# Stick-breaking attention on pairs of neighbouring keys

### Which function is being tuned?

```python
z = jnp.einsum("bhqd,bhkd->bhqk", qb, kb).astype(jnp.float32) * scale
mask = s_pos < t_pos
log_1m_beta = jnp.where(mask, -jax.nn.softplus(z), 0.0)
log_beta = -jax.nn.softplus(-z)
log_a = log_beta + lax.cumsum(log_1m_beta, axis=3, reverse=True) - log_1m_beta
a = jnp.where(mask, jnp.exp(log_a), 0.0)
outs.append(jnp.einsum("bhqk,bhkd->bhqd", a.astype(vb.dtype), vb))
```

### What does the change do?

Keys are now handled in units of 256. The two tiles of a unit do not hold keys 0 to 127 and 128 to 255, but the even and the odd keys; the keys are put in that order when they are written to `kT`, and the values by a strided read of the weights' operand `hT1`. For an even key with exponential a and the odd key behind it with b, the two logarithms are taken together, since (1 + a)(1 + b) = 1 + (a + b(1 + a)). VectorE computes b(1 + a) in place of b, and adds a; one logarithm, one product with `tri` (and with `upper`) and one second exponential E serve both keys; one product with E, broadcast over the two tiles, gives both weights. The clamp falls from 2.35e17 to 3.58e9. On the diagonal the units are 512 or 256 queries wide, where tiles had 512, 384, 256 and 128, and the mask is 256 columns wide. There are two buffers each of `ee` (now a whole unit), `mm` and `sp`, and one of `ff`, where there were three of `ee` and two each of `sp` and `ff`; `mm` and `sp` lie at the same addresses. Of panel 1, keys and values (projection tiles 4 to 15) are computed among the attention steps of panel 0. At the start TensorE waits for one of the three constant loads and ScalarE's wait for the parameters is moved behind the first norm.

```diff
-def slot(i, n):
+def unit(i, u):
     J = i % 4
-    p, r = divmod(n, 4 * (J + 1))
-    kt = 4 * J + 3 - r
-    return p, kt, max(kt - 4 * J, 0) * 128, r == 0, kt == 0
+    p, r = divmod(u, 2 * (J + 1))
+    kb = 2 * J + 1 - r
+    return p, kb, max(kb - 2 * J, 0) * 256, r == 0, kb == 0
...
         add("sa", i, n)
+        if n % 2:
+            add("mu", i, n)
+            add("cl", i, n)
         for f in fill:
             add(*f)
-        add("mu", i, n)
...
+        elif 6 <= n < 18:
+            add("inb", 1, n - 2)
+            add("ev", 1, n - 2)
...
# TensorE
+                    if par == 1 and u >= 1:
+                        e.wait_ge(sm["ln"], g)
+                        for h in range(2):
+                            ins = e.matmul(ps[:, 2 + h, c0:512], lhsT=tri, rhs=sp[(g - 1) % 2][:, h, c0:512],
+                                           start=first, stop=last, skip_group_check=True)
...
-                                ins = e.matmul(ps[:, h, c0:c0 + 128], lhsT=maskq, rhs=ident, start=False, stop=True,
+                                ins = e.matmul(ps[:, h, c0:c0 + 256], lhsT=ident, rhs=maskk[par], start=False, stop=True,
...
+                        for t in range(2):
+                            for h in range(2):
+                                ins = e.matmul(ps[64 * h:64 * h + 64, 4, c0:512],
+                                               lhsT=v[:, 2 * kb + t, 64 * hd:64 * hd + 64],
+                                               rhs=ee[(g - 2) % 2][:, t, h, c0:512], start=first and t == 0,
+                                               stop=last and t == 1, skip_group_check=True)
+                        if not last:
+                            e.wait_ge(sm["e2"], g - 1)
+                            for h in range(2):
+                                ins = e.matmul(ps[:, 2 + h, c0:512], lhsT=upper, rhs=sp[(g - 2) % 2][:, h, c0:512],
+                                               start=False, stop=False, skip_group_check=True)
...
# ScalarE
+                    if par == 1 and u >= 1:
+                        e.activation(out=ff[:, :, c0:512], in_=ps[:, 2:4, c0:512], func=AF.Exp,
+                                     scale=-1.0).then_inc(sm["e2"], 1)
+                    if n < NSLOT[i]:
+                        e.activation(out=ee[g % 2][:, par, :, c0:512], in_=ps[:, 0:2, c0:512],
+                                     func=AF.Exp).then_inc(sm["e1"], 1)
+                    if par == 0 and 1 <= u <= NSLOT[i] // 2:
+                        e.wait_ge(sm["mp"], g)
+                        e.activation(out=sp[(g - 1) % 2][:, :, c0:512], in_=mm[(g - 1) % 2][:, :, c0:512], func=AF.Ln,
+                                     bias=1.0).then_inc(sm["ln"], 1)
...
# VectorE
+                elif k == "cl":
+                        e.tensor_scalar_min(out=ee[g % 2][:, :, :, c0:512], in0=ee[g % 2][:, :, :, c0:512],
+                                            scalar1=CLAMP).then_inc(sm["cp"], 1)
+                        e.scalar_tensor_tensor(out=od, in0=ev, scalar=1.0, in1=od, op0=ALU.add,
+                                               op1=ALU.mult).then_inc(sm["uu"], 1)
+                        e.tensor_tensor(out=mm[g % 2][:, :, c0:512], in0=ev, in1=od, op=ALU.add).then_inc(sm["mp"], 1)
...
+                        e.tensor_tensor(out=ee[g % 2][:, :, :, c0:512], in0=ee[g % 2][:, :, :, c0:512],
+                                        in1=ff[:, None, :, c0:512].broadcast_to([128, 2, 2, 512 - c0]),
                                         op=ALU.mult).then_inc(sm["mu"], 1)
```

More of the change, by code:

```diff
@@ L46 @@
 SBASE = [sum(NSLOT[:i]) for i in range(9)]
-def slot(i, n):
+UBASE = [n // 2 for n in SBASE]
+def unit(i, u):
     J = i % 4
-    p, r = divmod(n, 4 * (J + 1))
-    kt = 4 * J + 3 - r
-    return p, kt, max(kt - 4 * J, 0) * 128, r == 0, kt == 0
+    p, r = divmod(u, 2 * (J + 1))
+    kb = 2 * J + 1 - r
+    return p, kb, max(kb - 2 * J, 0) * 256, r == 0, kb == 0
 DN_ORDER = [(0, 0), (0, 1), (1, 0), (1, 1), (0, 2), (0, 3), (1, 2), (1, 3)] + [(m, p) for m in range(2, 8) for p in range(4)]
 DN_POS = {mp: n + 1 for n, mp in enumerate(DN_ORDER)}
+INB_ORDER = [list(range(16)) for i in range(8)]
+INB_ORDER[1] = list(range(4, 16)) + list(range(4))
+INB_POS = [{g: n + 1 for n, g in enumerate(o)} for o in INB_ORDER]
 def rests(g):
-    i = max(j for j in range(8) if SBASE[j] <= max(g, 0))
-    return g - 4 * i - (g - SBASE[i]) // (4 * (i % 4 + 1))
+    if g <= 0:
+        return 0
+    i = max(j for j in range(8) if UBASE[j] <= g)
+    return g - 4 * i - (g - UBASE[i]) // (2 * (i % 4 + 1))
 def make_steps():
@@ L75, in slot_steps @@
         add("sa", i, n)
+        if n % 2:
+            add("mu", i, n)
+            add("cl", i, n)
         for f in fill:
             add(*f)
-        add("mu", i, n)
-        if n >= 2 and slot(i, n - 2)[4]:
-            add("ao", i, slot(i, n - 2)[0])
+        if n % 2 == 0 and n >= 4 and unit(i, n // 2 - 2)[4]:
+            add("ao", i, unit(i, n // 2 - 2)[0])
     def inout(a, o, f):
@@ L155, in inout @@
             add("sgq", a, 1)
-            for k in range(2, 16):
+            for k in ks:
                 add("inb", a, k)
@@ L169, in inout @@
                     add("cv", a, k - 2)
+            if a == 1:
+                for t in range(6, 12):
+                    add("cv", a, t)
     def chain(i):
@@ L236, in window @@
                 todo = todo[1:]
-                add("sb", a, done_s)
                 done_s += 1
-            if a is not None and n in (28, 29):
+            if a is not None and n in (28, 29, 30):
                 slot_steps(a, ns + n - 28)
@@ L263, in make_steps @@
     k = 17
-    for n in range(18):
+    for n in range(19):
         slot_steps(0, n)
         if n < 16:
-            add("sb", 0, n)
             while k < 17 + n + 1 and k < 31:
@@ L270, in make_steps @@
                 k += 1
-        if n < 8:
-            add("n1q", 1, n)
-        elif n == 8:
+        if n < 4:
+            add("n1q", 1, 2 * n)
+            add("n1q", 1, 2 * n + 1)
+        elif n == 4:
             add("n1m", 1)
             add("n1r", 1)
-        elif n < 17:
-            add("n1s", 1, n - 9)
+            for m in range(8):
+                add("n1s", 1, m)
+        elif 6 <= n < 18:
+            add("inb", 1, n - 2)
+            add("ev", 1, n - 2)
     for s in chain(0):
@@ L402 @@
             _age[0] = _age[1] = _n
[L403 to L406, removed]
+        if _k % 2 and _u >= 1:
+            if unit(_i, _u - 1)[3]:
+                BANK_WAIT["su", _i, _u - 1] = [_last[2], _last[3]]
+            _last[2] = _last[3] = ("e2", UBASE[_i] + _u)
             _age[2] = _age[3] = _n
-        if _k >= 2 and slot(_i, _k - 2)[3]:
-            BANK_WAIT["av", _i, _k - 2] = [_last[4]]
-            _last[4] = ("ao", 4 * _i + slot(_i, _k - 2)[0] + 1)
+        if _k % 2 == 0 and _u >= 2 and unit(_i, _u - 2)[3]:
+            BANK_WAIT["av", _i, _u - 2] = [_last[4]]
+            _last[4] = ("ao", 4 * _i + unit(_i, _u - 2)[0] + 1)
             _age[4] = _n
     elif _s[0] in _free_run or _s[0] in ("n1m", "cm", "cvm", "crm", "am", "fm", "up") or (_s[0] == "dn" and _s[3] == 0):
-        _c = min(range(8) if _s[0] in _free_run else (5, 6, 7), key=lambda b: (_age[b], b))
+        _c = min(range(8) if _s[0] in _free_run and not _open else (5, 6, 7), key=lambda b: (_age[b], b))
         _key = _s[:3] if _s[0] in ("ina", "inb", "out", "up", "dn", "mx") else _s[:2]
@@ L468, in build @@
     W = [alloc("W%d" % k, [128, 2048], BF16) for k in range(NRING)]
-    ee = [alloc("e%d" % k, [128, 2, 512], BF16) for k in range(3)]
-    sp = [alloc("sp%d" % k, [128, 2, 512], F16) for k in range(2)]
-    ff = [alloc("f%d" % k, [128, 2, 512], BF16) for k in range(2)]
+    ee = [alloc("e%d" % k, [128, 2, 2, 512], BF16) for k in range(2)]
+    sp_at = off[0]
+    mm = [alloc("mm%d" % k, [128, 2, 512], BF16) for k in range(2)]
+    sp = [alloc("sp%d" % k, [128, 2, 512], F16, at=sp_at + 2048 * k) for k in range(2)]
+    ff = alloc("f", [128, 2, 512], BF16)
     hc = alloc("hc", [128, 2, 542], F32)
@@ L529, in _ @@
                     e.dma_start(out=cb[:, :], in_=cb_d).then_inc(sm["cst"], 16)
[L530 to L533, removed]
+            for l in range(L):
+                e.dma_start(out=pvt[l][:, :], in_=pv_d[l]).then_inc(sm["pv"], 16)
+            e.dma_start(out=ch[:, :], in_=ch_d).then_inc(sm["cs2"], 16)
+            e.dma_start(out=ones32[:, :], in_=cf_d[:, 0:128]).then_inc(sm["cs2"], 16)
             e.dma_start(out=trm[:, :], in_=cf_d[:, 128:256]).then_inc(sm["mk"], 16)
@@ L769, in _ @@
                     n = s[2]
-                    g = SBASE[i] + n
+                    u = n // 2
+                    par = n % 2
+                    g = UBASE[i] + u
+                    if par == 1 and u >= 1:
+                        _, _, c0, first, last = unit(i, u - 1)
+                        if first:
+                            free(("su", i, u - 1))
+                        e.wait_ge(sm["ln"], g)
```

(35 more changed lines are left out.)

113 lines of the change are left out of this document (51 added, 62 removed).

### What does the profiler show before the change?

How to read it: one execution, slowest core, us unless ns; L and a number is a source line. 1 busy time by engine, 2 the same in 40 slices (tenths; PEclk the granted TensorE clock), 3 DMA queues, 4 the chain that set the end, 5 groups by cost and what they waited for, 6 DMA issues and landing times.

```text
span 2376.8 us, 37695 instructions; the slowest of 8 cores (2356.4 to 2376.8 us)
## 1 busy us (share of the span) xinstructions
PE 2021.1 (85%) x9560; PEld 814.6 (34%) x9560; DVE 1573.8 (66%) x2422; ACT 1526.9 (64%) x2189; POOL 472.2 (20%) x497
## 2 busy tenths in 40 slices
PE   2769878988789988799888988899778998889898
PEld 1325332443224422234433533334222342223343
DVE  1757776588644878555886677758875487754583
ACT  1454775557776688894445467665768659889351
POOL 0010341012310023300241022211231101221032
PEclk9769998999899988899999999999998999889899
DMA  8628987744456434366676533344222351112443
GB/s 199 153 54 181 222 170 165 211 124 125 99 138 177 146 98 116 84 165 190 158 168 164 182 107 98 101 139 170 89 68 86 102 195 65 59 37 68 142 142 116
DMA packets 107052, 313.24 MB, mean 132 GB/s; under 512 B 12320, under 2 KB 13344, under 8 KB 106272
## 3 DMA queue, kind: packets, MB, share of 16 engines
q1 hardware_dynamic: 95904, 261.54, 34.2%
q0 software_dynamic: 10944, 49.29, 13.8%
HBM read 318.64 MB, written 66.06 MB: 162 GB/s over the span
## 4 chain that ended last, share of the span: by engine, by line
PE 50%; ACT 20%; DVE 13%; issue 13%; DMA 2%; POOL 1%; ACTq 1%; DVEq 0%; SPq 0%; POOLq 0%
PE ps L870 13%; PE ps L883 8%; PE ps L741 5%; PE ps L851 5%; ACT e L1001 4%; ACT sp L1016 4%; PE ps L730 4%; ACT L900 3%; PE ps L799 3%; ACT f L1007 3%; DVE acc L1234 3%; PE ps L790 2%; DVE e L1202 2%; PE ps L778 2%; DVE f L1211 2%
## 5 line engine op out<-in xcount | busy, mean ns | idle before, releaser
L870 PE MATMUL ps<-hT,W 128*128 128x512 bf16 x2816 | 680.1, 396 | 99.7 <-DVE G L1279 70.6
L870 PEld LDWEIGHTS ps<-hT,W 128*128 128x128 bf16 x2816 | 270.4, 101 | 467.1 <-issue 200.1
L1001 ACT ACTIVATE e<-ps 128x1024 bf16<-128x1024 f32 (+2 forms) x320 | 285.4, 892 | 160.6 <-PE ps L783 83.1
L1016 ACT ACTIVATE sp<-e 128x1024 f16<-128x1024 bf16 (+2 forms) x320 | 297.2, 929 | 141.8 <-DVE e L1202 132.2
L1202 DVE TENSOR_SCALAR e<-e 128x1024 bf16<-128x1024 bf16 (+2 forms) x320 | 171.4, 536 | 297.3 <-ACT e L1001 296.9
L1234 DVE SCALAR_TENSOR_TENSOR acc<-hc,pv,acc 128x512 f32<-128x512 f32 x480 | 365.2, 800 | 0.1
L883 PE MATMUL ps<-actb,W 128*128 128x512 bf16 x1408 | 354.7, 395 | 0.9 <-POOL actb L646 0.9
L1007 ACT ACTIVATE f<-ps 128x1024 bf16<-128x1024 f32 (+2 forms) x320 | 286.1, 894 | 30.6 <-PE ps L799 28.7
L1211 DVE TENSOR_TENSOR f<-e,f 128x1024 bf16<-128x1024 bf16 (+2 forms) x320 | 216.2, 676 | 107.7 <-ACT f L1007 105.1
L646 POOL TENSOR_TENSOR actb<-G,V 128x1024 bf16<-128x1024 f32 x88 | 208.0, 2381 | 328.2 <-ACT G L1102 325.9
L799 PE MATMUL ps<-sp,chs 128*128 128x512 f16 (+3 forms) x640 | 183.3, 370 | 86.6 <-ACT sp L1016 85.4
(11 more groups left out here) (108 smaller groups left out, 2082.1 us busy)
## 6 DMA issues: line engine op xcount, KB each, us to landing
W<-wb SPq DMA_DIRECT2D x252, 512.0 KB, 3.7
W<-wb SPq DMA_DIRECT2D x112, 352.0 KB, 3.1
xr<-xs SPq DMA_DIRECT2D x96, 256.0 KB, 3.6
W<-w POOLq DMA_DIRECT2D x36, 512.0 KB, 10.0
xr<-x SPq DMA_DIRECT2D x72, 256.0 KB, 4.5
wb<-W SPq DMA_DIRECT2D x36, 512.0 KB, 9.8
wb<-w POOLq DMA_DIRECT2D x36, 512.0 KB, 7.2
xs<-X SPq DMA_DIRECT2D x32, 256.0 KB, 5.0
```

What stands on the lines that cost most here:

```text
L870: ins = e.matmul(ps[:, b, :], lhsT=wt[:, 256 * kk + c:256 * kk + c + 128], rhs=hT2[:, kk, :], start=kk == 0, stop=kk == 7)
L1001: e.activation(out=ee[g % 3][:, :, c0:512], in_=ps[:, 0:2, c0:512], func=AF.Exp).then_inc(sm["e1"], 1)
L1016: e.activation(out=sp[g % 2][:, :, c0:512], in_=ee[g % 3][:, :, c0:512], func=AF.Ln, bias=1.0).then_inc(sm["ln"], 1)
```

### How long did it take before?

| | before |
|---|---|
| median of 3 runs | 2377.56 us (2376.46 to 2405.71) |
| the profiled execution, its own time | 2378.37 us |
| its span on the slowest core | 2376.8 us |
| TensorE busy | 2021.1 us (85%) |
| VectorE busy | 1573.8 us (66%) |
| ScalarE busy | 1526.9 us (64%) |
| GpSimd busy | 472.2 us (20%) |
| chain that ended last | TensorE 50%, ScalarE 20%, VectorE 13%, issue 13% |
| TensorE busy, 60 to 180 us | 83.2 of 120 us, granted clock 0.74 and 0.67 |
| TensorE busy, 180 to 240 us | 59.1 of 60 us, granted clock 1.00 |
| second exponentials, L1007 | 320, 286.1 us |
| waits of the up-projection, L870 | 99.7 us, 70.6 of them for VectorE's L1279 |

### Faster or slower?

Change in run time: +7.8%.

| | before | after |
|---|---|---|
| median | 2378.93 us (2376.46 to 2405.71, 4 runs) | 2562.19 us (2558.56 to 2668.64, 4 runs) |
| ratio | | 1.078 (95% interval 1.075 to 1.081), slower |
| span of the profiled execution | 2376.8 us | 2557.0 us |
| TensorE, VectorE, ScalarE busy | 2021.1, 1573.8, 1526.9 us | 1922.6, 1830.6, 1300.9 us |

The 4 runs of before include those above.

What follows compares the result with a forecast made beforehand. ScalarE and TensorE were taken as near full in down-projection stretches, all three engines in up-projection ones. About 104 us from panels plus 25 at the start, 130 in all, less 30 for stalls: 2377 less 100 is 2277 us, range 2215 to 2360.

Steps and rivals of the forecast that it cites:

- VectorE's price per unit: On VectorE, clamp, two joins and product: 3.9 us per unit against 2.2, about 250 us more over 160 units.
- The saving on ScalarE: On ScalarE, halved logarithms and second exponentials save about 290 us, so ScalarE stops being a limit.
- that on TensorE: On TensorE, half the tri products (92 us) and 320 of 576 upper products (90 us) go away.
- the 30 us for wider diagonals and masks: On TensorE, wider diagonals and masks give back perhaps 30 us of the saving, by estimate.
- The 1.2 us for each pair of tiles: On TensorE, 1.1 to 1.2 us less work per pair of tiles.
- those 17 us: In a long panel's down-projection stretch, 28 tiles: 14 x 1.2 = 17 us said to fall on TensorE's path.
- 30 us for new stalls: In the up-projection, 30 us set against the gains for stalls behind 4 us bursts of VectorE.
- VectorE at 93 of 100 us: In the up-projection stretch, some 20 tiles raise VectorE from 76 to about 93 of 100 us; hardly any gain there.
- The gain at the start: At the start, some 25 us gained: 12 projection tiles (14 us) move into idle TensorE time, first chain shortens.
- The way to the other side: Delayed evictions make up stretches VectorE-bound, 10 to 15 us each; with slower product about 2430 us; slower had chance 0.06.
- a product that loses its rate: On VectorE, the broadcast product might run slower, 1 us more per unit.

### Why was the prediction wrong?

The kernel became 7.8% slower (2562 us, 1.078, interval 1.075 to 1.081), where 2277 us were forecast. The main cause is the pair of operations that join an even and an odd key on VectorE (a scalar_tensor_tensor and an add, 291.5 us in all). A kernel without them, which leaves out the odd keys' share of the logarithm's sum and takes the logarithm of the clamped even tile alone, took 2328 us: 234 us less, and 2.3% less than before. They cost in two ways. With the logarithm no longer waiting for them, but all of their work still done, the kernel took 2478 us: 84 us are the delay that they put into a closed loop. Taking the work away as well gained another 150 us.

Below, a unit is a pair of even and odd tiles, and the up- and down-projection stretches are the parts of each panel's window in which TensorE does these projections, with attention steps between them.

Step by step:

- **VectorE's price per unit was right, and its total in part by luck.** The forecast was 3.9 us for a full unit where two tiles had cost 2.2, about 250 us in all. Clamp, two joins and product took 0.69, 1.23, 0.69 and 1.23 us, 3.84 us. VectorE's busy time grew by 257 us (1573.8 to 1830.6), but these operations account for only 213 of them (387.6 to 600.4 us; on the diagonal, units are narrower). The other 44 us are the 480 steps of the convolution on VectorE, which took 892 ns each where they had taken 800; no run shows why. The Trainium skill, "VectorE: DVE Perf Modes", section "The perf-mode tier table", gives 693 ns for a tensor_scalar and 1224 ns for a tensor_tensor on 2048 bf16 elements; the clamp (0.69 us) and the product with its broadcast operand (1.22 to 1.23 us) agree.
- **The saving on ScalarE was about as said, that on TensorE smaller.** Logarithms and second exponentials fell from 583.3 to 305.1 us, 278 where 290 were forecast. The products with `tri` and `upper` fell from 345.9 to 175.8 us, 170 where 182 were forecast, but TensorE's busy time as a whole by 98.5 us, where 152 were left after the 30 us for wider diagonals and masks. (Some matmul records are missing from the trace after; the kernel with the logarithm freed from the joins has all of them, and 98 us less than before.) The 1.2 us for each pair of tiles left those 30 us out; with them the forecast's own terms give 0.95 us a pair, 13 us instead of 17 for the 14 pairs of a long down-projection stretch. In the last such stretch TensorE's busy time did fall by 13 us, from 94.0 to 80.7.
- **The step that failed: that those 17 us "fall on TensorE's path" in the down-projection stretch.** That stretch grew from 101 to 118 us while all engines had time to spare. The path there was a loop through three in-order engines: clamp, two joins, logarithm, tri product, second exponential, product, and the next clamp behind it on VectorE, 7.33 us a unit as the median, where two tiles had taken 6.0. The forecast added up busy times per engine and never walked the chain of one unit. With the logarithm no longer waiting for the joins the distance fell to 6.14 us and all down-projection stretches together from 825 to 758 us; with each second exponential taken twice it rose to 8.44 us, and they to 902 us. Of the 100 us that these stretches had lost, 67 are thus the loop's; the other 33 went only with the work of the joins itself (724 us, where the kernel before had 726). Even then a unit took 6.15 us, no less than the old 6.0, and the saved TensorE time shortened nothing there.
- **The second step that failed: 30 us for new stalls, and that VectorE at 93 of 100 us would cost nothing beyond them in the up-projection stretches.** These stretches lost 82 us (1068 to 1150). VectorE was busy 162 of 192 us in the last of them, and over the whole run TensorE's wait before the up-projection rose from 99.7 to 215.5 us. That this is VectorE's work is shown twice: without the joins they fell from 1138 to 1033 us at the same distance between units (6.14 and 6.15 us), and two operations whose results nothing reads, 218 us of VectorE's time added to the kernel before outside its chain, made it 2481 us instead of 2379, with 62 of the 102 us in those stretches. A busy share under one was no proof of room. The evictions of the three banks that the up-projection has stand on VectorE in one order with the joins; whether it is the length of the bursts or their sum that counts, no run separates.
- **The gain at the start did not come.** 25 us were set for the projection tiles that move among the first attention tiles and for a shorter first chain. TensorE's first wait, for constants, did fall from 33.9 to 20.9 us, but the first up-projection matmul started at 219.4 us where it had started at 221.6. No run took this part alone, so why it gained so little is open.
- **The way to the other side was half seen.** It named the evictions behind VectorE's bursts, 10 to 15 us for each up-projection stretch; the six that hold attention units grew by 4 to 19 us. It reached 2430 us only together with a product that loses its rate, which it didn't; the 100 us of the down-projection stretches it did not see at all.

Two things are open. The loop could not be opened by order alone: when VectorE did the clamp and join ahead of the product, the kernel took 2871 us. With TensorE and ScalarE reordered as well it took 2709 us, since TensorE then waited 427 us for the product of the unit ahead before it multiplied by the values. And with the logarithm freed from the joins the distance stopped at 6.14 us, because the next even tile's exponential waits until one of the two buffers of `ee` has been read by the product with the values. A third buffer of `ee`, which might help in both, was not tried.

### What carries over to other kernels?

Before a change that shifts work between engines is priced by busy times, walk one unit through all engines in their issue order and close the loop: what must end before the same instruction of the next unit may start. If that loop is longer than the busiest engine's share, the loop is the price, and operations placed in it count with their full duration, even on an engine that is half idle. Then look for the next loop behind it, over the buffers: here 2.2 us taken out of the first one gained 1.2 us a unit, because a loop of 6.14 us through the two buffers took over. And do not count an in-order engine that evicts for another one as free up to 100%: in the last up-projection stretch, VectorE busy 78% of the time went with 0.9 us of waits of TensorE before the up-projection, 84% with 23.8 us.

### What was not expected of the hardware?

A scalar_tensor_tensor of 1024 bf16 elements from and to SBUF took 1.23 us, as long as a tensor_tensor of 2048 (1.22 to 1.23 us), and one of 512 took 0.69 us, as long as a tensor_tensor of 1024: per element it costs twice a plain bf16 product. The product of 2048 elements with an operand that repeats over a middle dimension took less (1.22 to 1.23 us) than two products of 1024 without one (0.69 us each). Between two VectorE operations of which the second waits for the first, the timeline shows a short idle time: 0.10 to 0.11 us from the clamp to the scalar_tensor_tensor, and 0.24 us from that to the add, which waits for two semaphores of TensorE as well; with those two waits moved to the logarithm it was 0.10 us there too.
